# A decoder layer on eight cores: convolution of two chunks in one operation, halo products moved into the last superpair's slots, and a separate load for the first keys of attention

### What is the reference?

```python
# x (4, 8192, 1024); attention 8 heads x 64; LRU width 512; D_FF 2816
h = rmsnorm(x, norm1_g) * (1.0 + sc1) + sh1
q, k, v, xr, gr = split(h @ w_in, ...)            # 5 x 512 columns
q = rmsnorm(q per head); k = rmsnorm(k per head)
attn = moba_attention(q, k, v)                    # top 3 of the past blocks of 256 keys, by q . mean(k), and the own block
xr = causal_dwconv(xr, lru_conv_w, lru_conv_b)    # width 4: y = sum_j x[t-3+j] * w[j] + b
r = sigmoid(xr @ w_a + b_a); i = sigmoid(xr @ w_x + b_x)   # per head
log_a = -8 * r * softplus(-lam)
u = sqrt(1 - exp(2 * log_a)) * (i * xr)           # then the scan h[t] = a[t] * h[t-1] + u[t]
lru = scan(exp(log_a), u) * gelu(gr)
mix = concat([rmsnorm(lru), rmsnorm(attn)])
x = x + g1 * (mix @ w_out)
h2 = rmsnorm(x, norm2_g) * (1.0 + sc2) + sh2
gate, val = split(causal_dwconv(h2 @ w_up))       # width 3
x = x + g2 * ((silu(gate) * val) @ w_down)
```

### Which lines change?

Four things are done.

1. The two chunks of the convolution input lie in one tile, and each tap and each step handles both chunks of a channel group at once (1024 elements a partition instead of 512). There are 4 blocks of a superpair in slots 1, 4, 8 and 12 instead of 8 in slots 1, 2, 4, 6, 8, 9, 11 and 13; semaphore counts follow.
2. The halo tokens' projections, gates and norms are issued in slots 0 to 6 of the last superpair (w == 8), their choice scores in slots 22 to 25. The halo's LRU norm stays at the end. The norm of the last full chunk moves by one slot.
3. Attention loads keys 0 to 1023, queries 0 to 511, their choice and one-hot rows, and values 0 to 1023 of head 0 first, on semaphores of their own; units 0 to 3 wait for these alone, and unit 4 for the rest of head 0. Head 1's one-hot rows are issued behind head 0's loads. The ones in the value tiles are written by GpSimd instead of VectorE, and only the weighted sums wait for them.
4. Three semaphores of the block choice become one with counts.

```diff
-            XR = [sb("XR%d" % i, [128, 4, 515]) for i in range(2)]
+            XR = sb("XR", [128, 4, 2, 515])
...
             def lru_job(T, off):
-                d = T - 32 - off
-                return d // 8 if d >= 0 and d % 8 == 0 and d // 8 < 32 else None
-
-            TEND = 32 * 8 + 46
+                return JOB_AT.get(T - off)          # the same slots
+
+            NORM_AT = {64 + 32 * P if P < 7 else 289: P for P in range(8)}
+            TEND = 302
...
                 @block.tensor
+                        if w == 8:
+                            if t == 0:
+                                e.wait_ge(s_hh, 8)
+                            if t < 4:
+                                kq_product(8, 0, "Q", t)
+                                xg_product(8, 0, "G", t)
+                            if 1 <= t <= 4:
+                                kq_square_sum(8, 0, "Q", t - 1)
+                            if t == 22:
+                                halo_scores()
+                            if t == 24:
+                                halo_transposes()
...
-                    e.wait_ge(s_hh, 8)
-                    for p in range(4):
-                        kq_product(8, 0, "Q", p)
-                        xg_product(8, 0, "G", p)
-                        kq_square_sum(8, 0, "Q", p)
...
                     y_square_sum(8)
...
                 @block.scalar
-                    def conv_tap(P, m):
-                        k, s = m // 2, m % 2
+                    def conv_tap(P, k):
...
-                        e.activation(out=XC[:, k, s, :], in_=XR[s][:, k, 3:515], func=AF.Identity, scale=CW[:, k, 3:4], bias=CB[:, k:k + 1]).then_inc(s_tap, 1)
+                        e.activation(out=XC[:, k, :, :], in_=XR[:, k, :, 3:515], func=AF.Identity, scale=CW[:, k, 3:4], bias=CB[:, k:k + 1]).then_inc(s_tap, 1)
...
-                        for m in range(8):
-                            if 1 <= w <= 8 and t == ([1, 2, 4, 6, 8, 9, 11, 13])[m] - 1:
-                                conv_tap(w - 1, m)
+                        for k in range(4):
+                            if 1 <= w <= 8 and t == (0, 3, 7, 11)[k]:
+                                conv_tap(w - 1, k)
...
+                        if w == 8:
+                            if t < 4:
+                                kq_square(8, 0, "Q", t)
+                                xg_out(8, 0, "G", t)
+                            if 1 <= t <= 4:
+                                kq_rstd(8, 0, "Q", t - 1)
+                                gelu_square(8, t - 1)
+                            if 2 <= t <= 5:
+                                for step in range(3):
+                                    gelu_sig(8, t - 2, step)
...
-                    for p in range(4):
-                        kq_square(8, 0, "Q", p)
-                        xg_out(8, 0, "G", p)
-                        kq_rstd(8, 0, "Q", p)
-                        gelu_square(8, p)
-                        for step in range(3):
-                            gelu_sig(8, p, step)
...
                 @block.vector
-                    def conv(P, m):
-                        k, s = m // 2, m % 2
-                        e.wait_ge(s_tap, 8 * P + m + 1)
+                    def conv(P, k):
+                        e.wait_ge(s_tap, 4 * P + k + 1)
                         e.wait_ge(s_hb, 4 * P + 2)
                         for jj in range(3):
                             if jj > 0:
-                                e.wait_ge(s_cv, 24 * P + 3 * m + jj)
-                            e.scalar_tensor_tensor(out=XC[:, k, s, :], in0=XR[s][:, k, jj:jj + 512], scalar=CW[:, k, jj:jj + 1], in1=XC[:, k, s, :], op0=ALU.mult, op1=ALU.add).then_inc(s_cv, 1)
+                                e.wait_ge(s_cv, 12 * P + 3 * k + jj)
+                            e.scalar_tensor_tensor(out=XC[:, k, :, :], in0=XR[:, k, :, jj:jj + 512], scalar=CW[:, k, jj:jj + 1], in1=XC[:, k, :, :], op0=ALU.mult, op1=ALU.add).then_inc(s_cv, 1)
...
+                        if w == 8:
+                            if 2 <= t <= 5:
+                                p = t - 2
+                                e.wait_ge(s_ga1, 33 + p)
+                                e.scalar_tensor_tensor(out=TG[p % 2][:, 0:NH], in0=TG[p % 2][:, 0:NH], scalar=GA_, in1=GG[p][:, 0:NH], op0=ALU.add, op1=ALU.mult).then_inc(s_gd, 1)
+                                q_out(8, p)
+                            if t == 23:
+                                choice(8, 0, NH)
+                            if t == 25:
+                                choice_out(8, 0)
...
                 @block.gpsimd
-                                e.wait_ge(s_cv, 24 * P + 6 * k + 3 * s + 3)
+                                e.wait_ge(s_cv, 12 * P + 3 * k + 3)
                                 e.tensor_copy(XCb[j % 2][:, s, :], XC[:, k, s, :]).then_inc(s_xb, 1)
...
-                    for p in range(4):
-                        gelu_out(8, p)
+                        if w == 8 and 3 <= t <= 6:
+                            gelu_out(8, t - 3)
...
                 @block.sync        # attention
+                    def load_first():
+                        e.dma_start(out=KX[0][0:64, 0:1024], in_=KT_s[0:64, 0:1024]).then_inc(q_fk, 16)
+                        e.dma_start(out=QX[0][0:64, 0:512], in_=QT_s[0:64, 0:512]).then_inc(q_fk, 16)
+                        e.dma_start(out=QX[0][64:96, 0:512], in_=NS_s[0:32, 0:512]).then_inc(q_fk, 16)
+                        e.dma_start(out=KX[0][64:104, 0:1024], in_=oh[:, 0:1024]).then_inc(q_fk, 16)
+                        e.dma_start(out=VX[0][:, 0:8, 0:64], in_=V_s[0:8, :, 0:64].rearrange("t p d -> p t d")).then_inc(q_fv, 16)
...
-                    for i in range(2):
-                        e.dma_start(out=KX[i][64:104, :], in_=oh).then_inc(q_oh[i], 16)
-                        e.dma_start(out=QX[i][96:104, NQ:NT], in_=hq).then_inc(q_oh[i], 16)
+                    load_first()
+                    load_onehot(0, 1024)
                     load_head(0)            # from key 1024 and query 512 on
+                    load_onehot(1, 0)
                     load_head(1)
...
                 @block.tensor      # attention, scores(n); weighted(n) in the same way
-                        if n % HU == 0:
+                        if n == 0:
+                            e.wait_ge(q_fk, 64)
+                        if n == 4 or n > 4 and n % HU == 0:
                             e.wait_ge(q_oh[h % 2], 32)
                             e.wait_ge(q_hk[h % 2], 48 * (h // 2 + 1))
...
-                    for i in range(2):     # VectorE
-                        e.memset(VX[i][:, :, 64:128], 1.0).then_inc(s_one, 1)
+                @block.gpsimd
+                def _(e):
+                    for i in range(2):
+                        e.memset(VX[i][:, :, 64:128], 1.0).then_inc(s_one, 1)
```

More of the change, by code:

```diff
@@ L275, in build @@
             s_ga1 = sem("gelu_square"); s_gd = sem("gelu_poly"); s_gc = [sem("gelu_sig%d" % i) for i in range(3)]; s_gt = sem("gelu_ready")
-            s_gs = sem("gate_scores"); s_gad = sem("scores_masked"); s_mx = sem("scores_max"); s_th = sem("threshold"); s_ns = sem("choice_ready"); s_nt = sem("choice_transposed"); s_nv = sem("choice_columns")
+            s_gs = sem("gate_scores"); s_cst = sem("choice_step"); s_ns = sem("choice_ready"); s_nt = sem("choice_transposed"); s_nv = sem("choice_columns")
             s_zero = sem("zeroed")
@@ L283, in xgi @@
                 return 12 * w + (8 * s if kind == "X" else 4) + p if w < 8 else 96 + p
+            JOB_AT = {32 + 8 * j if j < 28 else 256 + 8 * (j - 28): j for j in range(32)}
+            NORM_AT = {64 + 32 * P if P < 7 else 289: P for P in range(8)}
             def lru_job(T, off):
-                d = T - 32 - off
-                return d // 8 if d >= 0 and d % 8 == 0 and d // 8 < 32 else None
-            TEND = 32 * 8 + 46
+                return JOB_AT.get(T - off)
+            TEND = 302
             with nc.Block() as block:
@@ L362, in _ @@
                                 e.dma_start(out=YL[:], in_=GE_s[:, P * 512:(P + 1) * 512].rearrange("(p r) n -> r p n", r=128)).then_inc(q_yl, 16)
-                        if 2 <= w <= 9 and t in (10, 10 + 1):
-                            for k in range(2 * (t - 10), 2 * (t - 10) + 2):
-                                store_lr(w - 2, k)
+                        for u in range(2):
+                            P = NORM_AT.get(T - 10 - u)
+                            if P is not None:
+                                store_lr(P, 2 * u)
+                                store_lr(P, 2 * u + 1)
                     e.wait_ge(s_kt, 100)
@@ L494, in y_square_sum, with halo_scores, halo_transposes @@
                         mm.then_inc(s_yss, 1)
+                    def halo_scores():
+                        e.wait_ge(s_kt, 100)
+                        e.wait_ge(s_nv, 16)
+                        for pr in range(4):
```

(84 more changed lines are left out.)

### What did one profiled run look like?

How to read it: one execution, slowest core, us unless ns; L and a number is a source line. 1 busy time by engine, 2 the same in 40 slices (tenths; PEclk the granted TensorE clock), 3 DMA queues, 4 the chain that set the end, 5 groups by cost and what they waited for, 6 DMA issues and landing times. The chain is left out here.

```text
span 3365.2 us, 47295 instructions; the slowest of 8 cores (3340.6 to 3365.2 us)
## 1 busy us (share of the span) xinstructions
PE 2928.5 (87%) x14778; PEld 1326.1 (39%) x14778; DVE 1806.5 (54%) x3029; ACT 2269.8 (67%) x3021; POOL 266.0 (8%) x312
## 2 busy tenths in 40 slices
PE   7887778777841899999999999958699999999999
PEld 7343234333310344444434444323334444444444
DVE  1278878777885222313223222135596776677665
ACT  0478878887873899999999999936543443343332
POOL 0012211221221000000000000000010110011000
PEclk9899988888875899999999999979899999999999
DMA  8343333333311512304313020069732102110111
GB/s 258 102 130 99 109 88 111 106 94 114 102 50 36 104 46 67 88 24 91 75 43 88 16 41 10 5 178 277 231 126 69 42 29 63 51 45 32 63 35 60
DMA packets 267622, 285.82 MB, mean 85 GB/s; under 512 B 88740, under 2 KB 177060, under 8 KB 266020
## 3 DMA queue, kind: packets, MB, share of 16 engines
q1 hardware_dynamic: 267380, 282.80, 29.6%
HBM read 196.65 MB, written 86.09 MB: 84 GB/s over the span
## 5 line engine op out<-in xcount | busy, mean ns | idle before, releaser
L1136 ACT ACTIVATE PP<-SB 128x1024 bf16<-128x1024 f32 x1096 | 1013.3, 1135 | 49.0 <-PE SB L1096 33.2
L1096 PE MATMUL SB<-QX,KX 96*128 96x512 bf16 x2176 | 661.5, 382 | 28.6 <-DMA QX<-NS_s 28.6
L1118 PE MATMUL OB<-PP,VX 128*128 128x512 bf16 x2176 | 650.1, 380 | 15.4 <-DVE AO L1165 13.5
L1456 PE MATMUL PU<-HX,WUP 128*128 128x512 bf16 x2816 | 621.4, 380 | 7.2 <-DVE AC L1564 6.5
L1161 DVE RECIPROCAL RD<-OB 64x512 f32<-64x512 f32 (+1 forms) x72 | 217.0, 3014 | 705.0 <-PE OB L1115 704.1
L1501 ACT ACTIVATE AC<-PU,FCB,FCW 128x512 f32<-128x512 f32 x352 | 254.4, 773 | 491.1 <-PE PU L1456 491.1
L1456 PEld LDWEIGHTS PU<-HX,WUP 128*128 128x128 bf16 x2816 | 274.6, 98 | 344.4 <-issue 17.4
L1561 DVE SCALAR_TENSOR_TENSOR AC<-PU,FCW,AC 128x511 f32<-128x511 f32 x352 | 248.8, 747 | 251.6 <-ACT AC L1501 244.4
L1096 PEld LDWEIGHTS SB<-QX,KX 96*128 96x128 bf16 x2176 | 212.1, 98 | 278.3 <-issue 35.3
L1468 PE MATMUL PY<-AR,WDN 128*128 128x512 bf16 x1408 | 313.5, 379 | 1.4 <-DVE AR L1517 1.3
L1118 PEld LDWEIGHTS OB<-PP,VX 128*128 128x128 bf16 x2176 | 163.2, 96 | 339.6 <-issue 310.0
(11 more groups left out here) (175 smaller groups left out, 3089.9 us busy)
## 6 DMA issues: line engine op xcount, KB each, us to landing
XT<-xT SPq DMA_DIRECT2D x64, 512.0 KB, 8.9
WS<-w_up SPq DMA_DIRECT2D x88, 256.0 KB, 3.3
WAP<-w_ada SPq DMA_DIRECT2D x64, 256.0 KB, 3.6
X<-xT SPq DMA_DIRECT2D x64, 256.0 KB, 4.8
X_s<-X SPq DMA_DIRECT2D x8, 2048.0 KB, 11.3
XP<-X_s SPq DMA_DIRECT2D x64, 256.0 KB, 2.8
out<-XP SPq DMA_DIRECT2D x64, 256.0 KB, 2.0
XP<-w_down SPq DMA_DIRECT2D x44, 256.0 KB, 2.9
```

The costliest lines, as they stand in the source:

```text
L1096: mm = e.matmul(s_[:, t, :], lhsT=kx[0:96, k0:k0 + 128], rhs=qx[0:96, c * 512:(c + 1) * 512], start=True, stop=not own0)
L1118: mm = e.matmul(ob[:], lhsT=vx[:, 2 * b + t, :], rhs=p_[:, t, :], start=first and t == 0, stop=False)
L1136: e.activation(out=PP[n % 3][:], in_=SB[n % 3][:], func=AF.Exp, scale=0.125)._wait_ge(s_qk, n + 1).then_inc(s_ep, 1)
L1456: mm = e.matmul(PU[i % 3][:, s, :], lhsT=WUP[:, kc, s * 2816 + m * 128:s * 2816 + (m + 1) * 128], rhs=HX[c % 2][:, kc, :], start=kc == 0, ...
```

### How fast was the old version?

| | |
|---|---|
| time before, median of 3 runs | 3360.82 us (3358.54 to 3439.97) |
| profiled execution, its own time | 3366.79 us |
| span of its slowest core | 3365.2 us (cores: 3340.6 to 3365.2) |
| busy of the span: TensorE / VectorE / ScalarE / GpSimd | 2928.5 (87%) / 1806.5 (54%) / 2269.8 (67%) / 266.0 us (8%) |
| mean granted TensorE clock of the slowest core | 0.936 |

### Did it help?

About level: a run takes 0.43% less time than it did.

| | before | after |
|---|---|---|
| time, median of 7 runs each | 3360.82 us (3358.54 to 3442.42) | 3349.05 us (3343.97 to 3356.02) |
| ratio | | 0.9957, 95% interval 0.9938 to 0.9977 |
| span of the slowest core in the profile | 3365.2 us | 3347.5 us (cores: 3326.9 to 3347.5) |
| mean granted TensorE clock of that core | 0.936 | 0.935 |

The change makes the kernel faster by 0.43% by the ratio: 14.5 us of 3360.8, and by the interval 8 to 21 us. The two medians are 11.8 us apart, which lies inside that interval. Two runs of the kernel before took about 3440 us, a slower state of the chip, and the ratio leaves them out.

The account below looks back on a forecast made before the run. The prediction took no engine as full in the projection stage: they wait for each other in turn. Its terms, 4 + 10 + 8 + 6 = 28 us off 3360.8, gave 3333 us, expected between 3312 and 3356.

Parts of the forecast that it names:

- The convolution beside the projections: First seven superpairs of the projection stage: a third of VectorE's saving from 96 wider convolution steps counts, 10 us.
- The convolution in the last superpair: Last superpair, VectorE busy 55.3 of 60 us: its 4.3 us of saved convolution time counts in full.
- The halo behind the last slot: End of projection stage: halo products' 11.8 us leave the path, 4 us charged for slot operations and waits; net 8 us.
- The start of attention: First loads of attention: four units start on a small piece, the fifth waits for the rest of the head; 6 us.
- The way to a loss: Coarser convolution blocks delay key and value evictions, 45 us less savings elsewhere, some 3376 us; slower by over 2%: 0.02.

### Why was the prediction right in direction and forecast twice the gain?

The kernel got faster by 14.5 us (0.43%) where 28 us (0.8%) were forecast. Most of the gain is the convolution: with that part alone the stretch with projections fell from 849.0 to 839.9 us, and in six profiles with the new convolution it was 833 to 840. Most of the missing gain was lost in two places: the halo tokens' operations lengthened the last superpair by 10.4 us where 4 were charged, and a load of w_out (the output projection's weights) at the end of the queue stopped TensorE in attention for 8.75 us, which the forecast did not have at all. Another 3.4 us are the convolution's gain in the last superpair, which hardly came.

- **The convolution beside the projections: 10 us forecast, 9 to 16 measured.** The forecast took a third of the VectorE time saved, since no engine is full there. The time fits, but that is luck in part, as the work was mis-sized: it put 34.6 us of VectorE time as saved, from the mean of 824 ns for 512 elements and 1288 ns for a 1024-element operation elsewhere. Busy time fell by only 11.6 us, 158.1 to 146.5, as the wide step takes 1526 ns on the mean, and a third of the seven eighths of that which lie beside projections would have been 3.4 us. The median of the wide step is 1284 ns against 750 for the short one, so two short steps cost 216 ns more than a wide one; on 96 pairs that is 20.7 us, and overlap with GpSimd (last section) took 9 of them. What the forecast didn't count: the idle time before the steps fell by 20.5 us, and ScalarE's taps went from 64 of 801 ns to 32 of 1228 (medians), 12 us less. Which of these gave how much of the 9 to 16 us no run shows.
- **The convolution in the last superpair: 4.3 us forecast in full, 0.9 measured.** The forecast counted VectorE's saving in full because VectorE was busy 55.3 of 60 us there. That window was the fullest part: from the superpair's conv halos to the last full norm VectorE was busy 68.6 of 93.5 us. And a busy engine isn't always the one that sets the end of the stretch. With the convolution alone the second channel group came 5 us earlier and the third 0.9: its gate product is issued behind the transposes of the block choice, which in both kernels had waited 9 us. That this order caps the gain is read from the traces and was not tried.
- **The halo behind the last slot: 8 us net forecast, 2.6 measured.** The 11.8 us left the tail as said (13.0 by the mark of the last scores). The charge for doing the same in the last superpair was 4 us and is 10.4: with the halo put back at the end, the stretch from the last key product to the last full norm fell from 120.5 to 110.1. The 4 us stood for small operations on a nearly full VectorE and for waits, and came from no row. In the first part of the superpair VectorE got 0.76 us more work and 7 us more idle time, and ScalarE 5.2 us more work: sixteen columns in four engines' queues cost waits, and perhaps ScalarE time, more than VectorE time. With the dependent steps spread over later slots the stretch took 117.3 us, and spread wider 116.3, so about 4 of the 10.4 were waits; about 2 are the halo's choice, and the last 4 are not settled.
- **The start of attention: 6 us forecast, no gain measured** (1123.2 to 1124.2 from the last full norm to the last scores, convolution changed in both; the loss of 1 is within the spread of the cores). The reasoning to the fifth unit, the first that needs the rest of head 0, was right: it runs 18.4 us after the first load instead of the first unit's 23.4, with four units done. It stopped there. The second and third chunks then finished before the first pieces of w_out, which are issued behind head 1, could land; VectorE stood in their cast for 17.2 us, and TensorE for 8.75 us behind it, as it needed the second chunk's output buffer. With two pieces of w_out issued ahead of head 1 the stretch took 1102.0 instead of the changed kernel's 1111.2 us. That is the main cause of the gain that was missed at this end, and it is shown. In the kernel before, w_out stood behind head 1 too, but the units came late enough for the casts: VectorE waited 7.8 us there, and TensorE did not wait for that output buffer. VectorE's row there:

```profile
1125.75 1.10 DVE L1144 TENSOR_SCALAR WOUT<-WS,MIXG 128x512 bf16<-128x512 f32 x2 [7.80 <-DMA WS<-w_out]
```

- **The way to a loss** did not show. It was that coarse blocks of convolution hold up key and value evictions by 45 us, less what is saved elsewhere, for some 3376 us (with all 28 us of the forecast taken off it would be 3378). The stretch with those evictions is shorter, not longer.

On the queue the Trainium skill, "DMA: Bandwidth & Descriptors", section "Queues, rings and completion order", says that each DMA engine consumes descriptors in ring order. The trace agrees: of ten 256 KB pieces of w_out the slowest, issued right behind head 1, took 18.6 us to land, and the median was 3.6 us.

The sum by marks: 9 to 16 us and 1 from the convolution, 2.6 from the halo, 1 lost by the new loads, in all 12 to 19 us; timed, 8 to 21.

### What carries over to other kernels?

When a load is split so that a stage starts earlier, follow every engine one or two chunks on: the next thing in the same queue may then be late, and an in-order engine that waits for it holds buffers that others need. Small dependent operations put into the slots of a busy stretch can cost more than their own durations, by the round trips between engines and by all that stands behind them: here 10.4 us, of which spreading them took 4.2 away. And where the mean duration lies well above the median, look for what runs beside the long ones: here it was another engine. Size an operation's saving by the median, and the contention apart.

### What did the runs show of the hardware?

VectorE's convolution steps and GpSimd's operations can lengthen each other when they run together. Three wide steps without GpSimd beside them, three steps with it, and the GpSimd operation among these (after the change, timeline):

```profile
959.33 4.05 DVE L829 SCALAR_TENSOR_TENSOR XC<-XR,CW,XC 128x1024 f32<-128x1024 f32 x3
...
967.67 5.96 DVE L829 SCALAR_TENSOR_TENSOR XC<-XR,CW,XC 128x1024 f32<-128x1024 f32 x3
...
969.73 2.82 POOL L1011 TENSOR_TENSOR XC<-XC,TMP 128x1024 f32<-128x1024 f32 x1 [5.05 <-ACT TMP L678]
```

The short steps before and the wide ones after, in ns (shortest, median, longest):

```profile
L811 DVE SCALAR_TENSOR_TENSOR XC<-XR,CW,XC x192: 727/750/2665, 190.6 to 1005.1; 128x512 f32<-128x512 f32 x192
```

```profile
L829 DVE SCALAR_TENSOR_TENSOR XC<-XR,CW,XC x96: 1272/1284/3195, 189.3 to 999.2; 128x1024 f32<-128x1024 f32 x96
```

Sorted by whether a GpSimd operation overlaps them in time, 68 of the 96 wide steps stand alone, and these took 1272 to 1287 ns each. The other 28 took 1274 to 3195 ns and hold all of the 23 us by which the group exceeds 96 times its median. Before, 166 of 192 short steps stand alone at 727 to 754 ns, and the 26 others hold the 14 us above the median. That difference is the 9 us that the overlap took from the saving. GpSimd's product, which takes 2.34 us where nothing holds it up, has a mean of 2739 ns after the change and had 2467 before. The Trainium skill, "GPSIMD Engine Reference", section "1. Specifications", says that GpSimd's SBUF interfaces are shared with VectorE, with contention against VectorE instructions that have two SBUF inputs. The convolution step has two, and these rows agree.
